# Stick-breaking attention: TensorE's order within a pair of steps, scores first or scores last

**Profile.** One profiled execution on the slowest core, in us unless ns is written; L12 is line 12 of the kernel. 1 busy time (PEld: TensorE's weight loads), 2 busy tenths in 40 slices (PEclk: granted clock), 3 DMA queues, 4 the chain that ended last, 5 costly groups with the idle time before them and its releaser, 6 DMA issues.

```text
span 2424.8 us, 28353 instructions
## 1 busy us (share of the span) xinstructions
PE 2280.3 (94%) x10366; PEld 1794.0 (74%) x10366; DVE 945.9 (39%) x1420; ACT 838.5 (35%) x1403; POOL 989.6 (41%) x444
## 2 busy tenths in 40 slices
PE   7999998999888899999897999999998779999997
PEld 6888886775446688888685888888776547888886
DVE  4211245456773511234665321124523652212245
ACT  5322223334653422222423332222333752322222
POOL 4444444553001544444452354444344313444442
PEclk9999999999987999999998999999999979999999
DMA  5222221331000132222131132222231001222221
GB/s 214 91 100 101 90 104 69 104 122 70 1 1 35 68 105 88 102 96 95 52 122 52 70 104 104 86 104 91 83 104 70 1 1 70 104 89 102 96 94 69
DMA packets 29224, 201.62 MB, mean 83 GB/s; under 512 B 3296, under 2 KB 3936, under 8 KB 5472
## 3 DMA queue, kind: packets, MB, share of 16 engines
q1 hardware_dynamic: 28512, 199.60, 23.3%
q10 hardware_dynamic: 640, 1.05, 0.2%
HBM read 197.49 MB, written 2.10 MB: 82 GB/s over the span
## 4 chain that ended last, share of the span: by engine, by line
PE 86%; DVE 6%; ACT 4%; POOL 2%; issue 1%; DMA 0%; DVEq 0%; ACTq 0%; SPq 0%; POOLq 0%
PE PS L800 26%; PE PS L801 26%; PE PS L802 26%; PE PS L1063 2%; PE PS L1032 2%; POOL X L404 2%; DVE ACC L1224 1%; PE PS L991 1%; DVE NMAX L1405 1%; PE PS L1166 1%; ACT PT L591 1%; PE PS L1154 1%; PE PS L837 1%; DVE XL L1216 1%; PE PS L901 0%
## 5 line engine op out<-in xcount | busy, mean ns | idle before, releaser
L382 POOL TENSOR_TENSOR WL<-RAW,WH 128x1024 fp32r<-128x1024 f32 x368 | 909.7, 2476 | 1305.1 <-ACT WH L437 1305.0
L800 PE MATMUL PS<-XH,WH 128*128 128x512 f32 (+1 forms) x2168 | 853.7, 394 | 32.5 <-DVE XL L1216 32.3
L801 PE MATMUL PS<-XL,WH 128*128 128x512 f32 (+1 forms) x2168 | 842.5, 389 | 0.0
L802 PE MATMUL PS<-XH,WL 128*128 128x512 f32 (+1 forms) x2168 | 842.3, 389 | 0.0
L437 ACT ACTIVATE WH<-RAW 128x1024 fp32r<-128x1024 f32 x368 | 388.4, 1060 | 1300.7 <-PE PS L802 1263.6
L800 PEld LDWEIGHTS PS<-XH,WH 128*128 128x128 f32 x2168 | 412.0, 190 | 127.5 <-issue 38.0
L801 PEld LDWEIGHTS PS<-XL,WH 128*128 128x128 f32 x2168 | 412.3, 190 | 84.9 <-issue 3.8
L802 PEld LDWEIGHTS PS<-XH,WL 128*128 128x128 f32 x2168 | 411.5, 190 | 83.6
L1267 DVE TENSOR_TENSOR HL<-WORK,HH 128x512 fp32r<-128x512 f32 x80 | 186.0, 2325 | 257.2 <-ACT HH L550 208.8
L800 PE MATMUL PS<-HH,WH 128*128 128x512 f32 x704 | 274.2, 390 | 6.3 <-DVE HL L1267 6.3
L802 PE MATMUL PS<-HH,WL 128*128 128x512 f32 x704 | 273.9, 389 | 0.0
(11 more groups left out here) (176 smaller groups left out, 1590.7 us busy)
## 6 DMA issues: line engine op xcount, KB each, us to landing
RAW<-wstream SPq DMA_DIRECT2D x183, 1024.0 KB, 4.8
X<-xT SPq DMA_DIRECT2D x1, 2048.0 KB, 16.1
outT<-WORK SPq DMA_DIRECT2D x8, 256.0 KB, 2.2
RAW<-wstream SPq DMA_DIRECT2D x2, 512.0 KB, 6.0
WORK<-memT SPq DMA_DIRECT2D x1, 1024.0 KB, 7.4
PB<-WORK ACTq DMA_DIRECT2D x8, 127.8 KB, 2.4
CST<-consts SPq DMA_DIRECT2D x1, 912.0 KB, 11.4
WORK<-constsb SPq DMA_DIRECT2D x1, 256.0 KB, 12.1
```

Of the source, the lines that this page charges most:

```text
L382: pool.tensor_tensor(WL[:, s, :, :].rearrange("p a b -> p (a b)"), RAW[:, s, :], WH[:, s, :, :].rearrange("p a b -> p (a b)").bitcast(F), ...
L800: pe.matmul(o, wh, xh, start=start, stop=False)
L801: pe.matmul(o, wh, xl, start=False, stop=False)
L802: return pe.matmul(o, wl, xh, start=False, stop=stop)
```

**Starting point.**

| what | before |
|---|---|
| median of three runs | 2432.6 us (2428.06 to 2435.11) |
| the profiled execution, its own time | 2426.57 us |
| its span | 2424.8 us |
| TensorE matmul busy, whole span | 2280.3 us (94%) |
| ScalarE, VectorE, GpSimd busy, whole span | 838.5, 945.9, 989.6 us |
| first and last start of a score matmul (L1154) | 1861.4 and 1956.1 us |
| last start of a value matmul (L1179) | 1968.6 us |
| 1900 to 1920 us: TensorE, ScalarE, VectorE, GpSimd busy | 15.10, 14.91, 13.89, 7.84 of 20 us |
| granted TensorE clock, 1900 to 1920 and 1920 to 1940 us | 1.00 and 0.83 |
| granted TensorE clock, 1960 to 1980 and 1980 to 2000 us | 0.72 and 0.50 |

**Computes.**

```python
z = jnp.einsum("bhtd,bhsd->bhts", qb, kb) * scale
causal = s_idx < t_idx
log_not = jnp.where(causal, jax.nn.log_sigmoid(-z), 0.0)
tail = lax.cumsum(log_not, axis=3, reverse=True) - log_not
log_a = jax.nn.log_sigmoid(z) + tail
a = jnp.where(causal, jnp.exp(log_a), 0.0)
outs.append(jnp.einsum("bhts,bhsd->bhtd", a, vb))
```

**Change tried.** The scores of a pass move from the start of TensorE's loop body to its end, behind the tails and the values. The waits, the operations and the order on the other engines stay.

```diff
             for t in range(0, n + LAG_V, 2):
-                if t < n:
-                    sb_scores(t)
-                    sb_scores(t + 1)
                 if 0 <= t - LAG_T < n:
                     sb_tail(t - LAG_T)
                     sb_tail(t + 1 - LAG_T)
                 if t >= LAG_V:
                     pe.wait_ge(sb_a, t - LAG_V + 2)
                     sb_values(t - LAG_V)
                     sb_values(t + 1 - LAG_V)
+                if t < n:
+                    sb_scores(t)
+                    sb_scores(t + 1)
```

**Forecast.** No engine is full; a ring of waits sets the pace. About 1.15 us more per mean pair over some 22 intervals gives 25 us, with the clock 28 us: 2460 us, between 2446 and 2480.

**Effect.** The edit cost 2.2% of the run time.

| what | before | after |
|---|---|---|
| median of four runs | 2433.86 us (2428.06 to 2436.99) | 2487.03 us (2482.42 to 2489.21) |
| ratio, 95% interval | | 1.0215 (1.020 to 1.023) |
| the profiled execution, its own time and its span | 2426.57, 2424.8 us | 2487.62, 2485.8 us |
| first score matmul starts (L1154) | 1861.4 us | 1873.3 us |
| last value matmul starts (L1179) | 1968.6 us | 2029.8 us |

The stage is the time from the first start of a score matmul to the last start of a value matmul. The change costs 53 us by the medians, and in the two profiled executions the stage is 156.5 - 107.2 = 49.3 us longer; what follows it takes the same time.

What follows compares the result with a forecast made beforehand.

Steps and rivals of the forecast that it cites:

- the order closes a ring: TensorE's order with scores last: scores of t+2 wait behind the tail of t-1, which needs the scores of t.
- The size of the ring at full clock: Pass of the stage: 6.4 us against 4.62 for 512 columns, about 6.0 against 4.1 for the next; 25 us in all.
- the drain: End of the stage, last scores to last values: about 3 us shorter, about as much as the fill gets longer.
- a few us more: TensorE gets emptier, and its granted clock already falls to 0.83 and 0.72: 28 us in all in place of 25.
- The way to a faster kernel that the forecast named: Remainders and tails hide in the wait for weights; scores' 0.8 us leaves the ring 24 times: 2413 us; faster 0.07.

**Why the direction was right and the size too small.**

The forecast was 2460 us, slower by 28; the kernel took 2487.03, slower by 53.

**What it had right: the order closes a ring.** TensorE works on two steps in one pass. The forecast said that with scores last, the scores of steps t+2 and t+3 stand behind the tail of step t-1; that tail needs GpSimd's remainder of t-1, that needs ScalarE's rounding of t-1, and ScalarE comes to it only after exp and ln of step t, which need the scores of t. This is the main cause of the measured outcome. With that one tail alone moved back behind the scores, the changed kernel took 2432.88 us against 2432.74 us for the kernel before, and the stage, from the first scores to the last values, 110.0 us in place of 156.5. There the scores still stood behind the values, so the values are a link of the ring and not what closes it. With the values put back behind the scores, and both tails left ahead, the median was 2451.49 us.

**The size of the ring at full clock was right too.** The sum walked through the rows of the kernel before came to 6.4 us for the 512-column pair and about 6.0 us for the next, and 25 us in all. With idle time of TensorE filled by matmuls of zeros, so that its mean clock in the stage was 0.99, the two together took 12.43 us, and the stage was 132.4 - 107.2 = 25.2 us longer than the kernel before's. (That stage ran at a mean clock of 0.90 itself, so 25.2 us is a little low: four pairs at a clock of 1.00 took 21.54 us with the zeros and 16.83 us in the kernel before, which over 23 pairs makes 27 us.) One small term didn't come: the drain, from the last scores to the last values, was to get about 3 us shorter and went from 12.5 to 12.8 us.

**The step that failed: "a few us more" for the clock.** The forecast saw that TensorE would stand idle for longer, and that the granted clock had already fallen to 0.83 and 0.72 in stretches of the kernel before, and then put 3 us on it, without a working. It measured 20 to 24 us: the kernel filled with zeros took 2467.3 us against 2487.03 (19.7 us), and its stage 132.4 us against 156.5 (24.1 us). So about half of the stage's loss of 49.3 us is the ring at full clock (25.2 us), and the other half (24.1 us; the two add up because both are taken against the run with zeros) is TensorE running the ring's own links at the lower of its two clock levels, 1.2 GHz in place of 2.4, for more than half of the stage: a mean granted clock of 0.71 between levels of 0.5 and 1.0 is (1 - 0.71) / 0.5 = 58% of it. In the ring's 512-column pass the scores took 2.06 us to hand over where they took 1.16, the tail 1.89 for 1.01, the values 1.05 for 0.65: 2.2 us more in one pass, all of it on TensorE, while the clip, exp, ln, rounding and remainder kept their times.

The two terms feed each other: a ring that leaves TensorE waiting lowers its clock, and that lengthens the ring where TensorE is one of its links. The profile of before gave the price of a slow pass, though not how many there would be. The matmuls on the ring come to about 2.8 us of a 6.3 us pass (1.16 + 1.01 + 0.65), and that kernel's profile had a stretch at 0.50, right behind the stage. If half of the passes had their matmuls doubled, 2.8 us would add 1.4 us a pass, 32 us over 23 passes. The half is a guess that no row of the kernel before supports; but the estimate shows that the term could be tens of microseconds, and a range up to 2480 us left no room for 25 and 32 us together.

What went before one such fall can be read in the timeline of the changed kernel: two waits of TensorE for the remainder, ahead of tails (L1166), then values (L1179) and scores (L1154) at the lower level. The granted clock is 1.00 from 1897 to 1903 us and 0.50 from 1903.5 to 1906.5 us. Start, length, engine, line, operation, and in brackets the idle time before it:

```profile
1897.96 0.50 PE L1166 MATMUL PS<-XH,SUMS 128*128 128x512 f32 x1 [0.91 <-POOL XL L412]
...
1900.25 0.70 PE L1154 MATMUL PS<-WORK 64*128 64x256 f32 x4
...
1903.10 0.33 PE L1166 MATMUL PS<-XH,SUMS 128*128 128x128 f32 x1 [1.70 <-POOL XL L412]
...
1903.58 1.98 PE L1179 MATMUL PS<-WORK 128*64 128x512 f32 x4
...
1905.49 1.56 PE L1154 MATMUL PS<-WORK 64*128 64x384 f32 x4
```

The values of 512 columns take 1.98 us here, and took 1.08 us at full clock with the zeros filled in; the scores of 384 columns 1.56 us, and 0.92 us before. A single wait of that length is not enough by what the traces show. The kernel before has such waits too, and stayed at a clock of 1.00 around this one, from 1900 to 1920 us:

```profile
1907.87 0.49 PE L1154 MATMUL PS<-WORK 64*128 64x128 f32 x4 [1.90 <-ACT WORK L773]
```

The Trainium skill, page "TensorE: Matmul & The Clock Gate", section "HAM oscillation — how this bites in real kernels", tells of a loop in which TensorE waits for a DMA in every turn and starts the next turn cold, at the lower level. The traces agree in part: the mean clock was 0.71 with the waits and 0.99 with the waits filled, but the waits here are for GpSimd, and not every pass starts at the lower level.

**The way to a faster kernel that the forecast named** did not come about: the tails were to hide in the wait of the scores for the weights, and that wait is all but gone (31 us in total before, under 2 us after), while the wait for the tails took its place.

The gain of the kernel with the values behind the scores divides between a shorter ring and a higher clock (0.81). Its quickest four passes, as one stretch, took 19.26 us at a mean clock of 0.94 (columns as in the stretches of the first section):

```profile
1958.02:1977.28 19.26, 14.21 (x82) 8.96 (x81) 10.35 (x25) 12.62 (x32) 6.32 (x9) 0.94 0.00 1
```

With zeros in the wait, and the values still ahead of the scores, four passes took 21.54 us at a clock of 1.00, 2.28 us more. Over 23 passes that is 13 us, so by this estimate at least 13 of the 31 us by which its stage was shorter are the ring; how the rest divides is not shown.

What stays open: why the executions of that kernel fall into two groups, three near 2433 us and six near 2452. The shorter ones have the higher mean clock (0.962 against 0.951), but none of them was profiled, so where in the program they had it, and why, is not shown. What makes the clock fall in one pass and not in another is open too.

**What to carry to other kernels.**

Each engine here takes its instructions in their order. So before an operation is moved behind another, follow the wait of everything that would then stand ahead of it through the order of every other engine. If the way leads back to an earlier turn of the operation moved (here from the tail to the remainder, the rounding, exp and ln, and the scores), the move closes a ring. When TensorE is itself a link of a latency ring, work out its links at the lower clock as well, and look how long the new order leaves it idle. An order with half the move (first tail ahead of the scores, second behind them) cost nothing (2432.88 us), so try a move in parts before judging it. And when an edit also changes the clock, compare passes at the same clock: a reordering on ScalarE and VectorE took 31 us off the median, of which passes at full clock account for about 8.

**What the runs showed of the hardware.**

More work made the kernel faster: 144 matmuls of zeros, 512 columns wide, raised the granted clock of the stage from 0.71 to 0.99 and took 19.7 us off the median. And code that no edit reordered, the 1860 us ahead of the stage, took from 1861.4 to 1878.6 us in the profiled executions of these kernels; between the profiles of before and after, where it took 11.9 us more, the granted clock differed there too (0.85 and 0.81 from 600 to 800 us, 0.90 and 0.81 from 1300 to 1400 us), so a difference of ten microseconds between two profiled spans is no evidence for a change made elsewhere.
